# Expert rows hosted by the recurrence units: one kind per unit instead of both

### What is the reference?

```python
def step(S, inp):                       # rwkv_scan, forward and backward
    w_t, k_t, v_t, kk_t, a_t = inp[:5]
    sa = jnp.einsum('bhvk,bhk->bhv', S, kk_t)
    S = (S * w_t[:, :, None, :] - sa[..., None] * (kk_t * a_t)[:, :, None, :]
         + v_t[..., None] * k_t[:, :, None, :])
    ...
def peer(h, p):                         # 256 tokens, 8 heads x 16 experts each
    ...                                 # eidx: the 128 experts of each token, gw: their weights
    u = jnp.take(p['peer_u'], eidx, axis=0)
    act = jax.nn.gelu(jnp.einsum('td,thkd->thk', hc, u), approximate=False) * gw
    v = jnp.take(p['peer_v'], eidx, axis=0)
    return jnp.einsum('thk,thkd->td', act.astype(hc.dtype), v)
...
for l in range(2):                      # first_block
    yc, ctx_states = token_mixer(hc, p, None, zeros, emit=not last)   # context mixer
    y, _ = token_mixer(h, p, rows, ctx_states, emit=True)             # latent mixer
    x = x + gt1 * y
    x = x + gt2 * peer(modulate(x, ...), p)
    if not last:
        xc = xc + cgt1 * yc
        xc = xc + cgt2 * peer(modulate(xc, ...), p)
```

### What does the change do?

A unit that begins with dot rows left hosts one in each of the 14 steps of the inversion and no value batch. A unit that begins with all 256 rows done hosts seven value batches, in front of it, behind the inversion's steps 2, 5, 8 and 11, and in the two chunks. Before, a unit with batches open hosted a row in every other step and five batches. The number of rows ahead of, between and behind the inversion is the same. The code is used by both mixers that have a job.

```diff
 # invert_pairs, VectorE
             unit.between(q, dve)
             k.step_of(2 + q)
-            if q % 2 or not values_open(k):
+            if q % 2 or not unit.values or not values_open(k):
                 use_rows(k, dve, 1)
 # invert_pairs, TensorE
-            if q in (3, 8):
+            if unit.values and q in ((2, 5, 8, 11) if unit.alone else (3, 8)):
                 k.step_of(2 + q)
                 use_batches(k, pe, 1)
 # rwkv_unit
     expert_turn(k)
+    values = k.job is not None and k.job.row == 2 * SLOTS
+    alone = values
     with k.stage() as block:
...
-            k.step_of(0)
-            use_batches(k, pe, 1)
+            if values:
+                k.step_of(0)
+                use_batches(k, pe, 1)
...
-        invert_pairs(k, block, names(..., following=following, marks=marks,
+        invert_pairs(k, block, names(..., following=following, marks=marks, values=values, alone=alone,
...
-                k.step_of(18 + 2 * n)
-                use_batches(k, pe, 1)
+                if values:
+                    k.step_of(18 + 2 * n)
+                    use_batches(k, pe, 1)
```

More of the change, by code:

```diff
@@ L925, in between @@
                 marks["G"] = k.vec_step.count
-        invert_pairs(k, block, names(Ld=b.Ld, LdT=b.LdT, NT=b.NT, E1=b.E1, E2=b.E2, E3=b.E3, X=b.X, TT=b.TT, following=following, marks=marks,
+        invert_pairs(k, block, names(Ld=b.Ld, LdT=b.LdT, NT=b.NT, E1=b.E1, E2=b.E2, E3=b.E3, X=b.X, TT=b.TT, following=following, marks=marks, values=values, alone=alone,
                                      ready=[marks["ready", 0], marks["ready", 1]],
```

### What does the profiler show before the change?

The page is one execution under the profiler, slowest core; times in us unless marked ns, Lnnn a source line. Parts: engine busy times, 40 slices in busy tenths (PEclk is TensorE's granted clock), DMA queues, the critical chain, the costliest instruction groups (busy, mean ns, idle before and its releaser), DMA issues. The chain is left out here.

```text
span 5551.1 us, 92049 instructions
## 1 busy us (share of the span) xinstructions
PE 3694.5 (67%) x37266; PEld 2805.8 (51%) x37266; DVE 2573.7 (46%) x5927; ACT 1032.0 (19%) x2636; POOL 1689.3 (30%) x1745
## 2 busy tenths in 40 slices
PE   7888875875777593665645788887200557566988
PEld 5677764764555362554421477776200114455777
DVE  2536636656666335686640124554899001332110
ACT  1124311122333111233210123331000000111110
POOL 0000000444775333366777200000377772000000
PEclk9899987987888796877876799998655777767999
DMA  6520024885986585678999432003599995101433
GB/s 258 196 96 3 3 102 169 301 302 198 326 322 238 189 315 192 224 244 271 330 376 409 182 121 77 3 3 102 184 408 406 404 409 217 46 17 43 136 116 122
DMA packets 299198, 1118.77 MB, mean 202 GB/s; under 512 B 33712, under 2 KB 39104, under 8 KB 290240
## 3 DMA queue, kind: packets, MB, share of 16 engines
q0 software_dynamic: 221184, 805.40, 39.1%
q1 hardware_dynamic: 77632, 307.95, 15.8%
HBM read 1112.18 MB, written 1.05 MB: 201 GB/s over the span
## 5 line engine op out<-in xcount | busy, mean ns | idle before, releaser
L1746 POOL DMA_INDIRECT ring<-in_peer_u,expert_number x626 | 705.8, 1128 | 1673.9 <-DVE expert_number L2049 1164.3
L167 PE MATMUL psum<-h,weight_ring 128*128 128x256 f32 x3904 | 870.6, 387 | 49.2 <-PEq L88 49.2
L1704 DVE CUSTOM_DVE_ANT_0 ring<-ring,tok 128x1024 f32<-128x1024 f32 x626 | 757.5, 1223 | 291.6 <-DMA ring<-in_peer_u,expert_number 275.4
L167 PEld LDWEIGHTS psum<-h,weight_ring 128*128 128x128 f32 x3904 | 758.3, 195 | 160.9 <-issue 50.6
L1729 PE MATMUL psum<-spare,picked 128*32 128x512 f32 x1728 | 318.8, 873 | 400.4 <-DMA spare<-in_peer_v,expert_turned 390.6
L1760 POOL DMA_INDIRECT spare<-in_peer_v,expert_turned x432 | 409.6, 948 | 116.3 <-issue 108.5
L1729 PEld LDWEIGHTS psum<-spare,picked 128*32 128x32 f32 x1728 | 65.8, 135 | 649.1 <-issue 649.1
L1895 DVE SCALAR_TENSOR_TENSOR x_tokens<-psum,gate,x_tokens 128x128 f32<-128x128 f32 x32 | 8.6, 343 | 568.4 <-PE psum L1884 568.4
L1986 PE MATMUL psum<-h,weight_ring 128*128 128x256 f32 x768 | 187.1, 400 | 44.0 <-DMA weight_ring<-in_w_q 29.3
L1393 PE MATMUL psum<-h,weight_ring 128*128 128x256 f32 x768 | 178.2, 395 | 28.1 <-PEq L88 23.7
L1986 PEld LDWEIGHTS psum<-h,weight_ring 128*128 128x128 f32 x768 | 151.1, 202 | 74.0 <-DMA weight_ring<-in_w_q 30.2
(11 more groups left out here) (553 smaller groups left out, 6833.9 us busy)
## 6 DMA issues: line engine op xcount, KB each, us to landing
weight_ring<-in_w_in SPq DMA_DIRECT2D x228, 512.0 KB, 3.6
ada_ring<-in_ada_w SPq DMA_DIRECT2D x34, 1024.0 KB, 9.4
weight_ring<-in_w_q SPq DMA_DIRECT2D x48, 512.0 KB, 4.7
weight_ring<-in_w_out SPq DMA_DIRECT2D x32, 512.0 KB, 3.6
weight_ring<-in_w_gate SPq DMA_DIRECT2D x32, 512.0 KB, 3.6
weight_ring<-in_w_mlp_in SPq DMA_DIRECT2D x32, 512.0 KB, 3.4
weight_ring<-in_w_mlp_out SPq DMA_DIRECT2D x8, 2048.0 KB, 8.1
ring<-in_ada_w SPq DMA_DIRECT2D x14, 1024.0 KB, 14.5
```

The lines of the kernel that those rows point to most:

```text
L167: mm = pe.matmul(k.bank(slot, tokens), ring[:, slot, j * P:j * P + P], rhs(j), start=(j == 0), stop=(j == w.kt - 1))
L1704: dve.tensor_tensor_reduce(place.rows, place.rows, b.tok[:, tile, :], 1.0, 0.0, ALU.mult, ALU.add, b.dots[:, tile, slot:slot + 1]).then_in ...
L1746: pool.indirect_dma_start(place.rows, None, b.tables["u"], bass.IndirectOffsetOnAxis(ap=b.number[:, r:r + 1], axis=0)).then_inc(place.sem, 16)
```

### How fast was the old version?

| | |
|---|---|
| time before, median of 3 | 5564.71 us (5559.15 to 5565.21) |
| profiled execution | 5552.87 us, span 5551.1 us |
| granted TensorE clock, mean | 0.817 |
| busy: PE, DVE, POOL, ACT | 67%, 46%, 30%, 19% |
| DMA over the span | 1118.77 MB, mean 202 GB/s |
| gathers of dot rows (L1746) | 626 + 142 |
| gathers for value batches (L1760) | 432 + 128 and smaller groups |
| eight units of the latent mixer | 1360 to 1873 us |
| its choice of experts ends | 2180 us |
| last four units of the context mixer | 2571 to 2826 us |
| stage that finishes these experts | 2826 to 3101 us |

### What did the forecast say?

The prediction took units hosting both kinds to be bound by DMA. From 5565 us, net +65 in the latent mixer and +43 in the context mixer, a little less for overlaps, gave about 5665 us, range 5615 to 5705.

### Faster or slower?

The edit cost 1.6% of the run time.

| | before | after |
|---|---|---|
| median of 10 runs each | 5561.93 us | 5649.22 us |
| ratio | | 1.0158, 95% interval 1.0135 to 1.0181 |
| profiled execution, its span | 5551.1 us | 5658.5 us |
| bytes moved, mean rate | 1118.77 MB, 202 GB/s | 1118.77 MB, 198 GB/s |

The kernel became slower by about 87 us.

What follows compares the result with a forecast made beforehand.

Steps and rivals of the forecast that it cites:

- a latent unit with dot rows alone: Latent recurrence: the 128 rows left are gone in five units of about 61 us, 57 and some 4 for emitted outputs.
- units which host both kinds are bound by DMA: Recurrence units with dot rows and value batches: 40 gathers, 21 MB, at 318 GB/s fill the whole 65 us.
- the latent recurrence falls by 45 us: Latent mixer: its eight units go from 513 us to 469, with three units of 52 us and 8 us for weighing.
- the tail behind the sort grows: Latent mixer's choice of experts: from seven to 24 batches behind the sort, each 6.8 us, +115 us.
- one batch less beside the output projection: Latent mixer, beside the output projection: one batch less there, -5 us.
- the context's last four units give back 25 us: Context mixer: the last four units go from 255 to about 230 us, -25 us.
- the finishing stage takes 68 more: Context mixer's finishing stage: two rows and 64 batches instead of 30 and 44, 27 MB more at 400 GB/s, +68 us.
- the latent mixer costs 65 us and the context mixer 43: Net sums of the two mixers: latent +65 us, context +43 us.
- The strongest way to the other side: Row units fall to 44 us of DMA, longer tail runs at 5.2 us a batch: about 5500 us; faster given 0.04.
- "for overlaps": Whole kernel: 5565 + 65 + 43, taken a little lower, to about 5665 us.

### Why was the prediction right?

The main cause: the recurrence carries fewer gathers than before, and the ones that it drops move to places where nothing else runs. The two traces show 74 us less in the latent recurrence against 120 us more behind the sort of its choice of experts, and 20 us less in the last four context units against 57 us more in the stage that finishes the experts. The kernel that had the new hosting and left out 17 of the 24 batches behind the sort took 5534.0 us against 5649.2: 115 us for 17 batches.

The forecast was 5665 us in a range of 5615 to 5705; the time is 5649.22, 87 us over before where about 100 were forecast. Point by point:

- That a latent unit with dot rows alone takes about 61 us, VectorE busy in most of it, and does not fall to its 44 us of DMA: right. It came out at 59.8 us, with 240 GB/s where the mixed unit had 318. With VectorE multiplying half the columns of each hosted row it took 53.0 us, with eight gather buffers in place of four 56.9, with both 47.5. VectorE's work and the four buffers thus both lengthen it, and the freed DMA capacity is not turned into time. The Trainium skill, "VectorE: DVE Perf Modes", section on the TRN2 errata, gives (N + 151) / 0.96 ns for the fp32 tensor_tensor add; for the dot rows, another two-operand instruction, that makes an estimate of 1224 ns at 1024 columns and 691 at 512. The traces agree, with 1221 and 690 ns for the dot rows.
- That units which host both kinds are bound by DMA: not tested. Their rows show a DMA share of 0.90 at 318 GB/s, but the finishing stage moves 401, and no run gave a mixed unit more buffers or smaller gathers. The forecast needs only their measured length.
- That the latent recurrence falls by 45 us: right in kind, too small. It fell by 73.8. The step that was mis-sized has two parts of about 15 us. The eight units were taken as 513 us before, from 1360 us on. That left out the 14 us from the first tile's Gelu on, in which the first unit's TensorE waited 11.75 us for its first value batch:

```profile
1360.48 1.93 PE L1729 MATMUL psum<-weight_ring,picked 128*32 128x512 f32 x8 [11.75 <-DMA weight_ring<-in_peer_v,expert_turned]
```

After the change the first unit hosts no batch and this wait is gone. And afterwards the recurrence took 454 us instead of 469: from the first unit's `CT` eviction (the copy out of PSUM near its start) to that of the first unit with batches 304 us, where 305 for five row units and 8 for weighing were forecast; 143 from there to the end, where 156 were forecast for three units; and 6 ahead of the first.
- A wait that neither the prediction nor its rows name is part of those 74 us. In the trace before, TensorE reached the first batch of tile 1 at the start of the last latent unit, and stood 21.4 us until its gathers had landed; the unit's own matmuls stood behind it in TensorE's program. After the change tile 0 is finished beside the output projection, and no unit has this wait.
- That the tail behind the sort grows from seven to 24 batches at 6.8 us each, +115 us: right. It has 24 batches at 6.85 us on average and grew by 119.9; the seven of before took 6.4 on average.
- That one batch less beside the output projection gives back 5 us: wrong. The stretch between recurrence and sort took 7 us more. The addition of tile 0 to the tokens, which stood between two units before, now stands there: from the last batch to the norm's matmuls are 6.7 us instead of 2.8. The rest lies ahead of the projection, and its cause stays open.
- That the context's last four units give back 25 us and the finishing stage takes 68 more: right in kind, both a little large. Measured are 19.8 and 56.5. The term that was mis-sized is the 64 batches of that stage: two batches had been gathered ahead and were used up at the end of the last unit, so the stage has 62.

```profile
2843.55 3.64 PE L1733 MATMUL psum<-more,picked 128*32 128x512 f32 x16
2846.96 2.34 PE L1733 MATMUL psum<-weight_ring,picked 128*32 128x512 f32 x16
```

With 18 batches more and 28 rows fewer, 23 MB at 401 GB/s make 57 us.
- That the latent mixer costs 65 us and the context mixer 43: with the new hosting in the latent mixer alone the kernel took 54 us more than before, in the context mixer alone 51 (interval 36 to 69). Together that is 105 against 87 for both, inside the intervals.
- The strongest way to the other side, row units of 44 us and a tail of 5.2 us a batch: neither came. The row units took 60 us, the tail 6.85 us a batch.

That the total lies only 16 us from the forecast is in part luck. The recurrence gave back 29 us more than forecast, three other terms came out 22 us dearer together, and the step from a sum of 108 us to about 100 "for overlaps" rests on no row.

### What carries over to other kernels?

In this kernel hosted work that needs two resources filled a stage best when both kinds were hosted together: the latent recurrence took 276 gathers (128 dot rows, 37 batches) in 527 us with mixed units, and 212 (128 rows, 21 batches) in 454 us with one kind per unit, 0.52 against 0.47 gathers a microsecond. Before moving work out of a stage in which transfers run with hardly a gap, look for where it will run instead, and price it there: here a batch cost 6.8 us in a place with nothing beside it. A stage that gets shorter is no gain by itself: the bytes were the same in both kernels (1118.77 MB), and what the recurrence gave back was paid again behind it.

Hosted work also brings its waits along: before the change the first batch of each tile stood ahead of a unit's own matmuls in TensorE's program, and TensorE waited 11.75 and 21.4 us there for gathers.

### What was not expected of the hardware?

The rate at which gathers land differed by stretch, though every gather has the same size: 231 to 260 GB/s in the row units, 275 in the tail behind the sort, 297 to 327 in units with value batches, and 401 in the finishing stage with its 16 value buffers. In the row units eight buffers and half rows together brought it to 301; what sets it elsewhere was not tested. The Trainium skill, "DMA: Bandwidth & Descriptors", section Specifications, puts the ceiling of the fabric at 435 GB/s; the finishing stage comes to 92% of it by these rows, and the next best of these stretches to 75%.

TensorE's mean granted clock differed between the units: 0.71 to 0.79 in the latent row units with whole rows, 0.73 with half rows, 0.78 to 0.80 with whole rows and eight buffers, 0.86 with half rows and eight buffers, and 0.99 to 1.00 in the units with value batches alone. It did not simply follow how long TensorE was busy: that was 40.9 of 51 us at 0.73 and 40.1 of 50 us at 0.86. Such a mean is made of two levels. In the last context unit after the change two like groups of 32 small matmuls stand one behind the other:

```profile
2814.82 1.15 PE L667 MATMUL psum<-TT,E 64*64 64x64 f32 x32
2822.35 1.97 PE L667 MATMUL psum<-TT,E 64*64 64x64 f32 x32 [6.38 <-DVE TT L631]
```

The first ran at a granted clock of 1.00 (2.4 GHz), the second, after TensorE had stood 6.4 us for VectorE, at 0.50 (1.2 GHz). How much of a row unit's length the lower level makes was not separated.
